# First up projection of a two-block transformer: 512 columns per matmul, two PSUM banks per chunk, a changed order on ScalarE and VectorE

## Chip, cores and metric

The kernel runs on one core of a Trainium2 chip. The metric is the device time of one execution in microseconds (us); the profile is of one further execution. TensorE is the matmul engine, VectorE and ScalarE do the elementwise work, SyncE issues the weight loads. In profile rows they are PE (its weight loads PEld), DVE, ACT and SP.

## What is computed

Two transformer blocks in float32 on 256 tokens of width 1024. The part that matters here is the gated feed-forward layer of the first block:

```python
def swiglu(x, norm_g, w_gate, w_up, w_down):
    h = rms_norm(x, norm_g)
    return (jax.nn.silu(h @ w_gate) * (h @ w_up)) @ w_down
```

D_FF is 2816. The norm's reciprocal root (`rstd`, one number per token) is applied to the results of the projection and not to x, so the matmuls can start before it is known.

## The kernel before

Activations lie with features on the 128 partitions and the 256 tokens along the free axis, x as 8 tiles (KT = 8) of 128 x 256. A float32 product is made of three matmuls in the type fp32r: each operand is split into a high part (a rounded copy, written by ScalarE) and a residue (operand minus high part, by VectorE), and the kernel adds w_hi x_hi, w_hi x_lo and w_lo x_hi. A weight is the stationary operand, 128 x 128; the moving one is a tile of x, 256 columns.

All weights arrive as 172 chunks of 128 x 2048 (1 MB) in one order, through three rotating buffers (U = 3) `raw`, `w_hi`, `w_lo`. SyncE reloads `raw` once `w_lo` of the chunk three before is made. `ahead(name, j, jm)` on ScalarE makes `w_hi` of the chunk j+2 (it waits for the load and for the matmuls of the chunk three before that one); on VectorE it makes `w_lo` of chunk j+2 (it waits for that `w_hi`). TensorE waits for `lo_done` of a chunk before its first matmul.

The first up projection, "up0", is 22 chunks (FT = 22). A chunk holds 128 gate columns and 128 up columns for all 8 tiles of x: 8 x 2 x 3 = 48 matmuls, into the two halves of one PSUM bank. Its outputs rotate over three banks G; TensorE reuses a bank once `evicted` says that VectorE has read it. Moving operand is B, the parts b_hi and b_lo. Banks D0 to D3 take the sums of the down projection that follows, "down0", 11 chunks, and D4 the norm's.

Each engine has its own instruction stream, written out in order, and runs it in that order. `count.each` writes the first three turns and the last one out; the turns between are a loop of three turns per pass. `early` is true in the turns written out. One turn j of up0 before the change:

- ScalarE (`gated_body` at L1130): `ahead`, then Silu of gate_z into gate_act, then `hidden_hi(j-1)`, which waits for `hid_done` and copies hid to hid_hi.
- VectorE (`gated_body` at L1683): multiplies the two halves of the bank by rstd into gate_z and up_z; `gated_hid(j-1)`, the product gate_act times up_z into hid; `hidden_lo(j-2)`, hid's residue; and last `ahead`.

In turn 0 both run `opening`, which makes w_hi and w_lo of chunks 2 and 3 and then rstd; the sum of squares for it is one more matmul behind chunk 1. ScalarE loads the Silu table once before its first Silu and once ahead of the loop. In the profile every Copy, Silu and Square of ScalarE stands under L918, the multiplies under L1329, adds under L1332, subtractions under L1335, matmuls under L499.

Of the kernel before, what the change touches and what calls it, by code (L numbers as in the profile page):

```python
# [23 lines left out]
F32R = mybir.dt.float32r  # L24
# [6 lines left out]
P = 128  # L31
T = 256
TT = T // P
DM = 1024
KT = DM // P
FF = 2816
FT = FF // P
U = 3
# [40 lines left out]
FIRST, COUNT, FIRST_OUT = {}, {}, {}  # L79
# [58 lines left out]
def program(nc, io, out):  # L138
    with ExitStack() as stack:
        place = {"at": (nc.sbuf_base + 31) // 32 * 32}  # L140

        def at(name, offset, shape, dtype=F32):
            return nc.alloc_sbuf_tensor_at(name, [P] + shape, dtype, offset=offset)

        def sb(name, shape, dtype=F32, size=None):
            offset = place["at"]
            nbytes = int(np.prod(shape)) * (1 if dtype == U8 else 4) if size is None else size
            place["at"] = offset + (nbytes + 31) // 32 * 32
            return at(name, offset, shape, dtype)
# [3 lines left out]
        w_hi = sb("w_hi", [U, CHUNK], F32R)  # L153
        w_lo = sb("w_lo", [U, CHUNK], F32R)

        x = sb("x", [KT, T])
        a_hi, a_lo = sb("a_hi", [KT, T], F32R), sb("a_lo", [KT, T], F32R)
        B_AT = place["at"]
        b_hi, b_lo = sb("b_hi", [KT, T], F32R), sb("b_lo", [KT, T], F32R)
        A, B = (a_hi, a_lo), (b_hi, b_lo)  # L160

        sq = sb("sq", [2, 2 * T])
        sq_sum = sb("sq_sum", [2 * T])
# [3 lines left out]
        rstd = sb("rstd", [T])  # L167
# [26 lines left out]
        H = place["at"]  # L194
# [3 lines left out]
        KB = 1024  # L198
# [26 lines left out]
        gate_z = at("gate_z", TR, [U, T])  # L225
        up_z = at("up_z", TR + 3 * KB, [U, T])
        gate_act = at("gate_act", TR + 6 * KB, [U, T])
        hid = at("hid", TR + 9 * KB, [U, T])
        CONV_T = 2 + T
        conv_in = at("conv_in", TR, [U, 2, CONV_T])  # L230
        conv_out = at("conv_out", TR + 6208, [U, 2, T])
# [22 lines left out]
        hy_probs_t = at("hy_probs_t", H + 31 * KB, [4, 512])  # L254
        hy_conv_in = at("hy_conv_in", TR, [4, CONV_T])
        hy_conv = at("hy_conv", TR + 4128, [4, T])
# [28 lines left out]
        G = [stack.enter_context(nc.psum_tensor(f"g{i}", [P, 512], F32)) for i in range(U)]  # L285
        D = [stack.enter_context(nc.psum_tensor(f"d{i}", [P, 512], F32)) for i in range(5)]
# [3 lines left out]
        def sem(name):  # L290
            return stack.enter_context(nc.semaphore(name))
# [3 lines left out]
        hi_done, lo_done = sem("hi_done"), sem("lo_done")  # L295
        piece_loaded = [sem(f"piece_loaded{i}") for i in range(4)]
        piece_hi, piece_lo, got_table = sem("piece_hi"), sem("piece_lo"), sem("got_table")
        chunk_done, evicted = sem("chunk_done"), sem("evicted")
# [3 lines left out]

        x_ready, x_gated = sem("x_ready"), sem("x_gated")
        x_hi_done, x_split = sem("x_hi_done"), sem("x_split")
        sq_done, sq_total, sq_for_pe, att_squared = sem("sq_done"), sem("sq_total"), sem("sq_for_pe"), sem("att_squared")
        mean_done, rough_done = sem("mean_done"), sem("rough_done")

# [4 lines left out]
        gate_done, act_done, tap_done, conv_done = sem("gate_done"), sem("act_done"), sem("tap_done"), sem("conv_done")  # L312
# [19 lines left out]
        act_own, dve_own, pool_own = sem("act_own"), sem("dve_own"), sem("pool_own")  # L332
# [147 lines left out]
        def _(pe):  # L480
            count = Counts(pe)
            due = {}
            free_at = {}
# [6 lines left out]
            def fill(b, last, full, drained):  # L490

                if last is not None:
                    last.then_inc(full, 1)
                due[drained] = due.get(drained, 0) + 1
                free_at[b] = (drained, due[drained])
                return free_at[b]
# [100 lines left out]
            def norm_sum(squares=SQUARES, bank=STAT):  # L597
# [2 lines left out]
                acquire(bank)  # L600
                fill(bank, mm(D[bank][:, 0:T], ones, squares[0][:, 0:T]), full_dve, mean_done)

            def outputs(name, moving):

                def body(j, jm):
                    early = isinstance(j, int)
                    chunk(name, j, jm, moving, fresh=early and j == 0)
                    if early and j == 1:
                        norm_sum()
                count.each(COUNT[name], body)  # L610
# [90 lines left out]
            for b in range(2):  # L701
                pe.wait_ge(sq_for_pe, count.next(sq_for_pe))
                acquire(b)
                for f in range(2):
                    last = mm(D[b][:, f * T:(f + 1) * T], ones, sq[:, b, f * T:(f + 1) * T])
# [9 lines left out]
            for h in range(4):  # L715
                pe.wait_ge(evicted, FIRST_OUT["w_cq"] + h + 1)
                acquire(h)
                for t in range(TT):
                    for d in range(2):
                        last = mm(D[h][:, t * T:(t + 1) * T], q_mem[:, 2 * h + d, t * P:(t + 1) * P], mem_k[:, 2 * h + d, :],  # L720
                                  d == 0, d == 1)
# [15 lines left out]
            for h in range(4):  # L737
# [4 lines left out]
                for d in range(2):  # L742
                    to, v = D[b][:, d * T:(d + 1) * T], slice((2 * h + d) * P, (2 * h + d + 1) * P)
                    mm(to, mem_v[:, 0, v], probs_t[:, h, 0:T], True, False)
                    last = mm(to, mem_v[:, 1, v], probs_t[:, h, T:2 * T], False, True)
# [6 lines left out]


            def ffn(layer, moving):
                outputs(f"up{layer}", moving)

                def body(j, jm):
                    pe.wait_ge(hid_split, count.next(hid_split, 2))
                    chunk_k(f"down{layer}", j, jm, (hid_hi, hid_lo), j * 2)
                count.each(COUNT[f"down{layer}"], body)  # L760

            ffn(0, B)


# [9 lines left out]
            for t in range(TT):  # L774
                tokens = slice(t * P, (t + 1) * P)
                mm(D[3][:, t * 8:(t + 1) * 8], hy_eps[0:1, tokens], ones[0:1, 0:8], t == 0, False)
                for f in range(4):
                    last = mm(D[3][:, t * 8 + 2 * f:t * 8 + 2 * f + 2], hy_rot[:, f, tokens], half_ones[:, 0:P:64], False, True)
# [3 lines left out]
            for t in range(TT):  # L782
                last = turn(D[1][:, t * P:(t + 1) * P], hy[:, 5, t * P:(t + 1) * P])
# [65 lines left out]
            for b in (1, 2):  # L849
                acquire(b)  # L850
                for f in range(2):
                    h = 2 * (b - 1) + f
                    last = mm(D[b][:, f * T:(f + 1) * T], gla_up[0:16, h * P:(h + 1) * P], gla_lr[0:16, :])
# [32 lines left out]
            for b in range(4):  # L886
                acquire(b)
                for f in range(2):
# [4 lines left out]
                    last = mm(to[:, P:T], gla_v[:, 1, v], gla_s[:, 1, b, :], False, True)  # L893
                fill(b, last, full_act, drained_act)
            for pair in range(2):
                acquire(pair)
                for i in range(2):
                    pe.wait_ge(o_squared, count.next(o_squared))
                    for f in range(2):
                        last = mm(D[pair][:, i * T:(i + 1) * T], ones, head_squares(2 * pair + i)[:, f * T:(f + 1) * T],  # L900
                                  f == 0 and i == 0, f == 1)
# [11 lines left out]
        def _(act):  # L913
            count = Counts(act)
# [14 lines left out]
            def ahead(name, j, jm):  # L929
                split_hi(j + (FIRST[name] + AHEAD), (FIRST[name] + jm + AHEAD) % U)  # L930
# [199 lines left out]
            def gated_body(j, jm):  # L1130
                early = isinstance(j, int)
                if early and j == 0:
                    opening("up0")
                elif not early or j > 1:
                    ahead("up0", j, jm)
                act.wait_ge(gate_done, count.next(gate_done))
                fn(gate_act[:, jm, :], gate_z[:, jm, :], ACT.Silu).then_inc(act_done, 1)
                if not isinstance(j, int) or j >= 1:
                    hidden_hi(j - 1, jm + 2, hid)
# [37 lines left out]
            for f in range(KT):  # L1177
                last = fn(x[:, f, :], x[:, f, :], scale=pcol("final_norm_g", f))
# [3 lines left out]
            for t, cols in ((1, slice(P, 3 * P)), (0, slice(0, P))):  # L1182
                act.wait_ge(max_done, count.next(max_done))
                fn(hy_sink[:, t, :], hy_sink[:, t, :], ACT.Exp).then_inc(sink_done, 1)
                for m in range(8):
                    last = fn(hy_scores[:, m, cols], hy_scores[:, m, cols], ACT.Exp, bias=neg_max[:, t, m:m + 1],
                              scale=hy_qscale[:, t, m:m + 1], accum_out=row_sum[:, t, m:m + 1])
# [4 lines left out]
            for f in range(2):  # L1192
                last = fn(hy_conv[:, f, :], hy_conv_in[:, f, 0:T], scale=pcol("hy_conv_w_2", f))
# [131 lines left out]
        def _(dve):  # L1325
            count = Counts(dve)

            def mul(out, a, b):
                return dve.tensor_tensor(out, a, b, ALU.mult)  # L1329

            def add(out, a, b):
                return dve.tensor_tensor(out, a, b, ALU.add)  # L1332
# [15 lines left out]
            def ahead(name, j, jm):  # L1348
                split_lo(j + (FIRST[name] + AHEAD), (FIRST[name] + jm + AHEAD) % U)

            def bank_of(name, j, jm):

                dve.wait_ge(chunk_done, j + (FIRST[name] + 1))
                return as_tiles(G[(FIRST_OUT[name] + jm) % U][:])
# [322 lines left out]

            def gated_hid(j, jm):
                dve.wait_ge(act_done, count.next(act_done))
                dve.wait_ge(evicted, j + (FIRST_OUT["up0"] + 1))  # L1680
                mul(hid[:, jm % U, :], gate_act[:, jm % U, :], up_z[:, jm % U, :]).then_inc(hid_done, count.one(hid_done))

            def gated_body(j, jm):  # L1683
                early = isinstance(j, int)
                if early and j == 0:
                    opening("up0")
                z = bank_of("up0", j, jm)
                mul(gate_z[:, jm, :], z[:, 0, :], rstd[:]).then_inc(gate_done, 1)
                mul(up_z[:, jm, :], z[:, 1, :], rstd[:]).then_inc(evicted, count.one(evicted))
                if not early or j >= 1:  # L1690
                    gated_hid(j - 1, jm + 2)
                if not early or j >= 2:
                    hidden_lo(j - 2, jm + 1, hid)
                if not early or j > 1:
                    ahead("up0", j, jm)

            count.each(FT, gated_body)
            gated_hid(FT - 1, (FT - 1) % U)
# [64 lines left out]
            for t, cols, width in ((1, TILE1, 2 * P), (0, TILE0, P)):  # L1763
# [6 lines left out]
                last = normalise(hy_scores, t, cols, width)  # L1770
# [226 lines left out]
            for b in range(2):  # L1997
                dve.wait_ge(full_dve, count.next(full_dve))
                for f in range(2):
                    h = 2 * b + f  # L2000
                    last = dve.tensor_scalar(gla_z[:, h, :], D[1 + b][:, f * T:(f + 1) * T], pcol("gla_gate_bias_2", h), None, ALU.add)
# [203 lines left out]
```

## Time and profile before

| | us |
|---|---|
| median of 3 runs | 1073.23 (1073.04 to 1073.65) |
| the profiled execution | 1072.69 |
| its span, first to last instruction | 1070.9 |
| TensorE busy | 1063.9 (99%) |
| VectorE busy | 819.6 (77%) |
| ScalarE busy | 645.6 (60%) |

Busy time of a matmul in this profile includes stretches in which the next already runs, so the pace of TensorE is read from start to start. A row of a timeline gives the start from the beginning of the span, the length, the engine, the line, the operation, output and inputs with shapes, how many instructions are merged (x), and in brackets how long the engine sat idle before and what ended it. An instruction's result is there at its start plus its length, and the next one on the same engine may start a little before.

### The profile page before, as it was taken

How to read it: one execution, taken by the hardware profiler on the slowest of the kernel's cores; microseconds unless marked ns; L12 is line 12 of the kernel's file. 1: busy time of each engine (PE TensorE's matmuls, PEld its weight loads, DVE VectorE, ACT ScalarE, POOL GpSimd, SP SyncE). 2: the span in 40 equal slices, each digit the busy share in tenths (PEclk: the TensorE clock that was granted, in tenths of full speed). 3: DMA queues.
4: the chain of work that ended last, by engine and by line, in shares of the span. 5: the costliest groups of instructions: out<-in, count | busy, mean ns of one | idle time of the engine just before them, and what ended most of it. 6: DMA issues, size and time to landing. Idle time of an engine off the chain costs nothing.

```text
span 1070.9 us, 21355 instructions
## 1 busy us (share of the span) xinstructions
PE 1063.9 (99%) x8496; PEld 1037.3 (97%) x8496; DVE 819.6 (77%) x1046; ACT 645.6 (60%) x898; POOL 2.7 (0%) x8
## 2 busy tenths in 40 slices
PE   9999999999999999999999999999999999999998
PEld 8988998999999999999999999999899999999998
DVE  7789876476666746898888885498998778888466
ACT  6666554456444436675787774475547587776453
POOL 0000000000000000000000000000000000000000
PEclk9999999999999999999999999999999999999999
DMA  9952463363545564544555546554332545455631
GB/s 343 232 186 80 163 231 118 119 225 141 196 167 186 197 204 150 188 152 134 188 172 181 196 170 234 194 180 159 127 127 102 198 157 196 175 188 197 229 131 74
DMA packets 30535, 187.00 MB, mean 175 GB/s; under 512 B 3735, under 2 KB 6520, under 8 KB 8840
## 3 DMA queue, kind: packets, MB, share of 16 engines
q1 hardware_dynamic: 29896, 185.05, 49.9%
q10 hardware_dynamic: 576, 1.05, 0.3%
q8 instruction: 47, 0.77, 0.3%
q14 instruction: 16, 0.13, 0.0%
HBM read 183.96 MB, written 1.34 MB: 173 GB/s over the span
## 4 chain that ended last, share of the span: by engine, by line
PE 94%; DMA 3%; DVE 2%; ACT 1%; issue 0%; SPq 0%; DVEq 0%; ACTq 0%
PE g L499 68%; PE d L499 25%; DMA raw<-weights 3%; DVE w_lo L1335 1%; PE d L502 1%; ACT w_hi L918 1%; DVE scores L1339 0%; DVE row_max L1422 0%; DVE qkv L1329 0%; DVE a_lo L1339 0%; DVE b_lo L1335 0%; DVE hy_conv L1339 0%; ACT hy_probs_t L918 0%; DVE hy_conv L1329 0%; ACT hy_att L918 0%
## 5 line engine op out<-in xcount | busy, mean ns | idle before, releaser
L1335 DVE TENSOR_TENSOR w_lo<-raw,w_hi 128x2048 fp32r<-128x2048 f32 (+1 forms) x175 | 389.2, 2226 | 79.0 <-ACT w_hi L918 78.5
L918 ACT ACTIVATE w_hi<-raw 128x2048 fp32r<-128x2048 f32 (+1 forms) x174 | 324.2, 1867 | 122.1 <-PE d L499 85.0
L499 PE MATMUL g<-a_hi,w_hi 128*128 128x256 f32 x1232 | 352.5, 286 | 1.3 <-DVE w_lo L1335 1.3
L499 PE MATMUL g<-a_hi,w_lo 128*128 128x256 f32 x1232 | 348.4, 283 | 0.0
L499 PE MATMUL g<-a_lo,w_hi 128*128 128x256 f32 x1232 | 348.4, 283 | 0.0
L499 PEld LDWEIGHTS g<-a_hi,w_hi 128*128 128x128 f32 x1232 | 236.0, 192 | 4.6 <-DVE w_lo L1335 3.6
L499 PEld LDWEIGHTS g<-a_lo,w_hi 128*128 128x128 f32 x1232 | 236.2, 192 | 0.3
L499 PEld LDWEIGHTS g<-a_hi,w_lo 128*128 128x128 f32 x1232 | 236.1, 192 | 0.0
L499 PE MATMUL g<-b_hi,w_hi 128*128 128x256 f32 x656 | 186.7, 285 | 0.4 <-DVE b_lo L1335 0.4
L499 PE MATMUL g<-b_hi,w_lo 128*128 128x256 f32 x656 | 185.6, 283 | 0.0
L499 PE MATMUL g<-b_lo,w_hi 128*128 128x256 f32 x656 | 185.6, 283 | 0.0
L499 PE MATMUL d<-hid_hi,w_hi 128*128 (+1 forms) x528 | 148.8, 282 | 0.0
L499 PE MATMUL d<-hid_lo,w_hi 128*128 (+1 forms) x528 | 148.6, 281 | 0.0
L499 PE MATMUL d<-hid_hi,w_lo 128*128 (+1 forms) x528 | 148.6, 281 | 0.0
L499 PEld LDWEIGHTS g<-b_hi,w_hi 128*128 128x128 f32 x656 | 125.9, 192 | 0.9 <-DVE b_lo L1335 0.6
L499 PEld LDWEIGHTS g<-b_lo,w_hi 128*128 128x128 f32 x656 | 125.9, 192 | 0.1
L499 PEld LDWEIGHTS g<-b_hi,w_lo 128*128 128x128 f32 x656 | 125.9, 192 | 0.0
L499 PEld LDWEIGHTS d<-hid_hi,w_hi 128*128 128x128 f32 x528 | 99.4, 188 | 0.1
L499 PEld LDWEIGHTS d<-hid_lo,w_hi 128*128 128x128 f32 x528 | 99.4, 188 | 0.0
L499 PEld LDWEIGHTS d<-hid_hi,w_lo 128*128 128x128 f32 x528 | 99.4, 188 | 0.0
L918 ACT ACTIVATE conv_out<-conv_in,par 128x256 f32<-128x256 f32 x88 | 48.1, 594 | 41.3 <-DVE conv_in L1329 41.3
L1329 DVE TENSOR_TENSOR conv_in<-g,rstd 128x512 f32<-128x512 f32 x44 | 30.4, 691 | 14.8 <-PE g L499 14.6
(304 smaller groups left out, 1252.2 us busy)
## 6 DMA issues: line engine op xcount, KB each, us to landing
raw<-weights SPq DMA_DIRECT2D x168, 1024.0 KB, 4.8
bias_tab<-bias_dram SPq DMA_DIRECT2D x8, 192.0 KB, 10.9
x<-x_t ACTq DMA_DIRECT2D x4, 256.0 KB, 5.4
raw<-weights SPq DMA_DIRECT2D x4, 256.0 KB, 6.5
raw<-weights SPq DMA_DIRECT2D x2, 512.0 KB, 7.5
mem_t<-mem_t SPq DMA_DIRECT2D x1, 1024.0 KB, 9.3
out<-x SPq DMA_DIRECT2D x3, 256.0 KB, 2.3
hy_swap<-hy_qk SPq DMA_DIRECT2D x4, 128.0 KB, 6.1
```

Source lines behind the costliest of these rows:

```text
L499: return pe.matmul(out, lhsT, rhs, start=start, stop=stop, skip_group_check=True)
L502: return pe.transpose(out, src, ident[0:n, 0:n])
L918: return act.activation(out, in_, func, **kw)
L1329: return dve.tensor_tensor(out, a, b, ALU.mult)
L1335: return dve.tensor_tensor(out, a, b, ALU.subtract)
```

## The change

The two parts of x's tile k are stored side by side (`b_both`), so that w_hi meets 512 columns, x_hi and x_lo, in one matmul, and w_lo meets x_hi in one of 256. Gate goes to a bank G, up to a bank D of its own; in each bank the upper 256 columns hold w_hi x_lo. ScalarE copies these upper halves to `gated_lo`; VectorE adds them to the lower halves, then multiplies by rstd. On VectorE `ahead` now comes before `gated_hid` and `hidden_lo`. In the opening turns `ahead` of chunk 4 moves to turn 0 on ScalarE and to turn 1 on VectorE. The down projection's first chunk waits until the last up chunks have left D0 to D2.

```diff
-        b_hi, b_lo = sb("b_hi", [KT, T], F32R), sb("b_lo", [KT, T], F32R)
-        A, B = (a_hi, a_lo), (b_hi, b_lo)
+        b_both = sb("b_both", [KT, 2, T], F32R)
+        A, B = (a_hi, a_lo), (b_both[:, :, 0, :], b_both[:, :, 1, :])
...
+        gated_lo = at("gated_lo", H + 44 * KB, [U, 2, T])
...
+            def gated_chunk(j, jm):
+
+                n = j + FIRST_OUT["up0"]
+                slot, ring = (FIRST["up0"] + jm) % U, (FIRST_OUT["up0"] + jm) % U
+                early = isinstance(j, int)
+                pe.wait_ge(lo_done, j + FIRST["up0"] + 1)
+                pe.wait_ge(evicted, n - (U - 1))
+                if early and j < U:
+                    acquire(ring)
+                for k in range(KT):
+                    if early and j == 0:
+                        pe.wait_ge(x_split, count.next(x_split))
+                    for f, bank in enumerate((G[ring], D[ring])):
+                        cols = slice(k * 2 * P + f * P, k * 2 * P + (f + 1) * P)
+                        mm(bank[:], w_hi[:, slot, cols], b_both[:, k, :, :].rearrange("p a t -> p (a t)"), k == 0, False)
+                        last = mm(bank[:, 0:T], w_lo[:, slot, cols], b_both[:, k, 0, :], False, k == KT - 1)
+                last.then_inc(chunk_done, 1)
+                if early and j == 1:
+                    norm_sum()
...
             def ffn(layer, moving):
-                outputs(f"up{layer}", moving)
+                if layer == 0:
+                    count.each(FT, gated_chunk)
+                    for j in range(FT - U, FT):
+                        free_at[(FIRST_OUT["up0"] + j) % U] = (evicted, FIRST_OUT["up0"] + j + 1)
+                else:
+                    outputs(f"up{layer}", moving)
...
                 if early and j == 0:
                     opening("up0")
-                elif not early or j > 1:
+                if not early or j > 2:
                     ahead("up0", j, jm)
+                act.wait_ge(chunk_done, j + (FIRST["up0"] + 1))
+                for bank, f in ((G, 0), (D, 1)):
+                    fn(gated_lo[:, jm, f, :], bank[(FIRST_OUT["up0"] + jm) % U][:, T:2 * T]).then_inc(lo_copied, 1)
+                if early and j == 0:
+                    ahead("up0", 2, 2)
                 act.wait_ge(gate_done, count.next(gate_done))
                 fn(gate_act[:, jm, :], gate_z[:, jm, :], ACT.Silu).then_inc(act_done, 1)
                 if not isinstance(j, int) or j >= 1:
...
             def gated_hid(j, jm):
                 dve.wait_ge(act_done, count.next(act_done))
-                dve.wait_ge(evicted, j + (FIRST_OUT["up0"] + 1))
+                dve.wait_ge(up_scaled, count.next(up_scaled))
                 mul(hid[:, jm % U, :], gate_act[:, jm % U, :], up_z[:, jm % U, :]).then_inc(hid_done, count.one(hid_done))
...
-                z = bank_of("up0", j, jm)
-                mul(gate_z[:, jm, :], z[:, 0, :], rstd[:]).then_inc(gate_done, 1)
-                mul(up_z[:, jm, :], z[:, 1, :], rstd[:]).then_inc(evicted, count.one(evicted))
+                ring = (FIRST_OUT["up0"] + jm) % U
+                dve.wait_ge(lo_copied, count.next(lo_copied))
+                add(gate_z[:, jm, :], G[ring][:, 0:T], gated_lo[:, jm, 0, :]).then_inc(dve_own, count.one(dve_own))
+                dve.wait_ge(lo_copied, count.next(lo_copied))
+                add(up_z[:, jm, :], D[ring][:, 0:T], gated_lo[:, jm, 1, :]).then_inc(evicted, count.one(evicted))
+                dve.wait_ge(dve_own, count.sent[dve_own])
+                mul(gate_z[:, jm, :], gate_z[:, jm, :], rstd[:]).then_inc(gate_done, 1)
+                dve.wait_ge(evicted, j + (FIRST_OUT["up0"] + 1))
+                mul(up_z[:, jm, :], up_z[:, jm, :], rstd[:]).then_inc(up_scaled, 1)
+                if early and j == 1:
+                    ahead("up0", 2, 2)
+                elif not early or j > 2:
+                    ahead("up0", j, jm)
                 if not early or j >= 1:
                     gated_hid(j - 1, jm + 2)
                 if not early or j >= 2:
                     hidden_lo(j - 2, jm + 1, hid)
-                if not early or j > 1:
-                    ahead("up0", j, jm)
```

## Rows read from the trace of the kernel before

**Rows 1.** Busy time by stretch: stretch, length, engines' busy time, granted clock, DMA share, GB/s.

```profile
227.80:354.96 127.16, 127.16 (x1060) 127.11 (x1059) 83.36 (x112) 63.25 (x70) 0.00 (x0) 1.00 0.52 182
...
6.00:9.00 3.00, 2.18 (x14) 1.48 (x12) 2.20 (x6) 2.46 (x6) 0.00 (x0) 1.00 1.04 351
```

**Rows 2.** Waits from 225 to 360: total us, times, longest.

```profile
ACT gate_act L918 <- DVE gate_z L1329: 51.6, 21, 2.8
DVE gate_z L1329 <- PE g L499: 36.3, 20, 1.9
```

**Rows 3.** Timeline of TensorE, first and last matmul of the second up0 chunk.

```profile
233.59 0.28 PE L499 MATMUL g<-b_hi,w_hi 128*128 128x256 f32 x1
...
239.23 0.28 PE L499 MATMUL g<-b_hi,w_lo 128*128 128x256 f32 x1
```

**Rows 4.** Timeline of TensorE, value projection: first and last of nine matmuls.

```profile
33.28 0.39 PE L499 MATMUL g<-w_lo,a_hi 128*128 128x512 f32 x1
...
35.10 0.39 PE L499 MATMUL g<-w_hi,a_hi 128*128 128x512 f32 x1
```

**Rows 5.** Timeline of ScalarE, cross attention: two reads of PSUM and the next instruction.

```profile
204.99 0.66 ACT L918 ACTIVATE a_hi<-d 128x256 fp32r<-128x256 f32 x2 [1.07 <-PE d L499]
205.54 1.92 ACT L918 ACTIVATE w_hi<-raw 128x2048 fp32r<-128x2048 f32 x1
```

**Rows 6.** Timeline of VectorE, one turn of up0's loop.

```profile
343.64 0.42 DVE L1329 TENSOR_TENSOR gate_z<-g,rstd 128x256 f32<-128x256 f32 x1 [1.80 <-PE g L499]
343.99 0.41 DVE L1329 TENSOR_TENSOR up_z<-g,rstd 128x256 f32<-128x256 f32 x1
344.32 0.42 DVE L1329 TENSOR_TENSOR hid<-gate_act,up_z 128x256 f32<-128x256 f32 x1
...
345.30 2.29 DVE L1335 TENSOR_TENSOR w_lo<-raw,w_hi 128x2048 fp32r<-128x2048 f32 x1
```

**Rows 7.** Timeline of ScalarE, the same turn.

```profile
344.11 0.42 ACT L918 ACTIVATE gate_act<-gate_z 128x256 f32<-128x256 f32 x1 [2.77 <-DVE gate_z L1329]
344.86 0.42 ACT L918 ACTIVATE hid_hi<-hid 128x256 f32 x1 [0.34 <-DVE hid L1329]
345.18 1.90 ACT L918 ACTIVATE w_hi<-raw 128x2048 fp32r<-128x2048 f32 x1
```

**Rows 8.** Timeline of VectorE at up0's end: a residue and the next step.

```profile
356.70 2.28 DVE L1335 TENSOR_TENSOR w_lo<-raw,w_hi 128x2048 fp32r<-128x2048 f32 x1
358.90 0.42 DVE L1329 TENSOR_TENSOR hid<-gate_act,up_z 128x256 f32<-128x256 f32 x1
```

**Rows 9.** Timeline of ScalarE in up0's opening.

```profile
240.43 0.42 ACT L918 ACTIVATE rough<-mean_sq 128x256 f32<-128x256 f32 x1 [3.37 <-DVE mean_sq L1376]
240.87 1.28 ACT L918 ACT_TABLE_LOAD   x1
...
244.37 1.90 ACT L918 ACTIVATE w_hi<-raw 128x2048 fp32r<-128x2048 f32 x1
246.19 0.42 ACT L918 ACTIVATE gate_act<-gate_z 128x256 f32<-128x256 f32 x1
```

**Rows 10.** Timeline of ScalarE in the second up projection's opening.

```profile
519.81 0.42 ACT L918 ACTIVATE rough<-mean_sq 128x256 f32<-128x256 f32 x1 [3.37 <-DVE mean_sq L1376]
520.13 1.90 ACT L918 ACTIVATE w_hi<-raw 128x2048 fp32r<-128x2048 f32 x1
```

**Rows 11.** Chain of work from 225 to 360: the norm's matmul.

```profile
239.51 0.43 PE d L499 x2
```

**Rows 12.** Timeline of TensorE: first and thirteenth matmul of the down projection.

```profile
354.96 0.28 PE L499 MATMUL d<-hid_hi,w_hi 128*128 128x256 f32 x1
...
356.39 0.28 PE L499 MATMUL d<-hid_hi,w_hi 128*128 128x256 f32 x1
```

**Rows 13.** Timeline of VectorE, opening: a step that waits for the one before.

```profile
240.88 0.43 DVE L1339 SCALAR_TENSOR_TENSOR newton<-mean_sq,rough 128x256 f32<-128x256 f32 x1 [0.48 <-ACT rough L918]
241.34 0.42 DVE L1329 TENSOR_TENSOR newton<-newton,rough 128x256 f32<-128x256 f32 x1
```

## The prediction before the change ran

> **What bounds the kernel now.** I read the page first, then the busy time by stretch, then the waits, then the timelines of one turn. TensorE is busy 99% of the span, so the only question in the first up projection is whether each matmul finds its operands. It does: from 227.80 to 354.96 TensorE is busy for the whole stretch at a granted clock of 1.00 [rows 1], while VectorE works 83.36 of 127.16 us and ScalarE 63.25. VectorE's evictions wait on TensorE 20 times, 36.3 us in all [rows 2]: VectorE is early, TensorE sets the pace. One chunk is 48 matmuls; the first and last of the second chunk start 5.64 us apart, 47 steps of 120 ns [rows 3], so a chunk takes 5.76 us and the 22 chunks some 127 us.
>
> **TensorE's part of the change.** Three matmuls of 256 columns become one of 512 and one of 256. The columns streamed stay the same; what goes is one start out of three. The value projections show 512 columns, in the same number type: eight steps in 1.82 us, 227.5 ns each [rows 4], against two of 120 ns. So a merge saves 12.5 ns, 16 merges 0.20 us a chunk, which then takes 5.56 us, and 22 chunks 4.4 us. The Trainium skill, page "TensorE: Matmul & The Clock Gate", section "Wait — 56ns, not 53.3ns?", gives a back-to-back matmul a fixed cost of only some 2.5 ns over its columns; by that, as an estimate, the 352 merges save 0.9 us. No row has the two widths alternating, so I keep the gain between 0 and 4.4 us and take 4.4. As the next part shows, it hardly matters.
>
> **The other engines' part.** Each chunk adds two ScalarE copies out of PSUM, and on VectorE two adds where two multiplies stood, then two multiplies more. By busy sums all fits: VectorE has 2.20 us for the weight residue and six short steps of about 0.33, 4.2 us, ScalarE about 3.0, both under 5.56. But the order matters more than the sums. Follow one turn j after the change, with time 0 at the start of ScalarE's first copy:
>
> - Two copies from PSUM start 0.275 us apart and the pair takes 0.66 [rows 5], so the first ends at 0.385, the second at 0.66. A handoff from engine to engine takes 0.05 to 0.12 us: gate_z ends at 344.06 and Silu starts at 344.11, hid ends at 344.74 and hid_hi starts at 344.86 [rows 6, 7]. I take 0.05 here.
> - VectorE's steps of 256 columns follow each other after 0.35 and 0.33 us [rows 6]. The adds start at 0.435 and 0.78, the multiplies at 1.12 and 1.45; the second add, which frees the banks, ends at 1.20.
> - Now the residue of chunk j+2's weights, ahead of the product: start 1.78. It takes 2.29 us, so w_lo is ready at 4.07; the next step can start 2.20 after it [rows 8], at 3.98.
> - There gated_hid(j-1) runs, 0.42 us, to 4.40.
> - ScalarE has meanwhile done its Silu and stands at hidden_hi(j-1), which waits for just that product. It is queued in order, so the next turn's `ahead` (w_hi of chunk j+3) and the next turn's copies stand behind it. hid_hi starts at 4.52, w_hi at 4.84 (0.32 later [rows 7]), and the next copies 1.82 after that (w_hi at 244.37, the next at 246.19 [rows 9]), at 6.66.
>
> So the change closes a ring: copies, adds, multiplies, residue, product, hid_hi, w_hi, copies. One turn of it costs 6.66 us, whatever TensorE does. Before, the product came ahead of the residue: hid starts 0.68 after gate_z and hid_hi 1.22 after it [rows 6, 7], and w_hi was through long before the next chunk ended (ScalarE then waits up to 2.8 us [rows 2]). The ring exceeds the new chunk by 1.10 us and the old one by 0.90. TensorE's wait is then for w_lo: chunk j+2 starts 4.07 after copies j.
>
> **Where the ring starts.** TensorE's two first chunks end 0.40 earlier, so rough, at 240.43 before [rows 9], starts at 240.03. A copy follows it after 0.32 with no table load, as a copy does in the second up projection [rows 10]: 240.35. Then w_hi of chunk 4, moved ahead of the first Silu (start 240.90, 1.90 long), the Silu table, which loads at 240.87 before and takes 1.28 [rows 9], and Silu at 244.12. Copies 1 start at 244.44, and this turn holds a residue, product and hid_hi: copies 2 at 249.3. Turn 2 has no residue (product at 251.1, hid_hi at 251.6 to 252.0), the table load ahead of the loop, again 1.28, runs to 253.3, w_hi of chunk 5 follows, copies 3 start at 255.2, w_lo of chunk 5 is ready at 259.2. TensorE ends chunk 1 at 238.95 instead of 239.35 (239.23 and a step [rows 3]), does the norm's sum in 0.43 [rows 11], and finishes chunks 2, 3 and 4 at 244.9, 250.5 and 256.05: the three w_lo made ahead carry it that far. First stall: 3.2 us.
>
> **The sum.** After that every chunk is held to the ring. 17 more chunk starts (6 to 21, and the down projection's first, whose weights are made in the same loop) lose 1.10 each: 18.7 us. Then a new wait: the down projection takes D0 to D2, and D2 is freed by the eviction of the last chunk. Copies 21 start at 255.2 + 18 x 6.66 = 375.1, the second add is done at 376.3; the down projection starts at 372.5 and comes to D2 after 12 matmuls, 1.43 us [rows 12], at 373.9: 2.4 us. Sum: -4.4 + 3.2 + 18.7 + 2.4 = +19.9 us. The profiled execution took 1072.69 us (span 1070.9 and 1.8 around it), 0.5 under the median of the runs shown; +19.9 gives 1092.6.
>
> What follows stays covered: w_lo of the third down chunk is ready at about 384.5, needed at 386; the rope angles then leave 1.3 us. If that cover is gone it costs 1 or 2 us more. The loads of raw wait for w_lo and so come later with the ring, never ahead of it. The changed layout of b leaves every other step's 256 columns adjacent: nothing.
>
> Bounds of the ring: with handoffs at zero it is 6.49. If both multiplies wait for their predecessors as newton does (0.46 from start to start [rows 13], 0.12 over), and w_hi is late by 0.1 where the loop branches, about 6.95. Over 18 turns that is -3 to +5 us, so the likeliest case alone spans 1089 to 1098.
>
> **The rivals.**
> *No ring, TensorE still sets the pace (faster).* It decides at a turn of 5.56 us: if 1.1 us of my chain overlaps, say because hid_hi does not hold w_hi back, TensorE runs through; the gain is 4.4, less up to 0.5 at D2, 1068.5. For it: the busy sums. Against it: hid_hi waits for hid in 22 turns already, and w_hi starts only after it [rows 7]. 0.08.
> *No ring, and the merge saves little:* the wide matmul next to a narrow one costs two narrow ones. Then 1072 to 1073. 0.02. It needs the first rival's mechanism too; within the ring it would leave 1092 to 1093, since TensorE waits anyway. The Trainium skill's 2.5 ns per matmul would lead here too: some 1072, no change that can be told.
> *TensorE's clock falls.* It would now wait about 1.1 us in each 6.66. In the trace it was busy 2.18 of 3.00 us from 6.00 to 9.00 at a granted 1.00 [rows 1], so short waits did not lower it. If all of chunks 5 to 21 ran at 1.2 in place of 2.4 GHz, a chunk would take 11.1 us, 17 x 4.5 = 76 us more: 1168. 0.03. A single drop at the 3.2 us stall would hide in the ring's slack. The Trainium skill's same page, section "Part 1: The HAM clock gate", says that idling gates the clock to half.
> *A ring of another length*, outside my bounds: below 6.4 (1076 to 1088) 0.05, above 7.0 (1099 and up) 0.03.
>
> **How the numbers follow.** The ring as worked out: 0.79; faster 0.08, same 0.02, clock 0.03, other rings 0.08. The predicted time is the likeliest case's, 1092.6. The range 1087 to 1099 takes in its bounds and the nearest of the other rings, about 0.82; the faster case stays out. A change within 0.2% (2 us) can't be told from none. Faster 0.09, same 0.02, slower 0.89.
>
> **What would show it.** ScalarE's hid_hi waits on VectorE's hid some 2 us in each of 18 turns; TensorE waits on w_lo about 1.1 us in each chunk, 3 us once before chunk 5, and on D2 once; gate_z to gate_z is 6.6 to 6.7 us. The 512-column matmuls step by 227 and the 256-column ones by 120 ns between waits. It is wrong if w_hi of chunk j+3 starts before hid of j-1 ends, or if TensorE has no wait on w_lo in the loop.

## Result and the profile after

The changed kernel takes 1093.64 us, median of four runs (1092.54 to 1095.89), against 1073.44 (1073.04 to 1073.78): the ratio is 1.0192 [1.0179, 1.0204], about 20 us slower. Its profiled execution took 1092.84 us, 20.15 above the one before. Lines have moved: matmuls stand under L501, ScalarE under L945, multiplies under L1361, adds under L1364, subtractions under L1367.

The page of the changed kernel, span and busy time:

```profile
span 1091.0 us, 20812 instructions
PE 1066.7 (98%) x8144; PEld 1019.2 (93%) x8144; DVE 833.8 (76%) x1090; ACT 657.5 (60%) x942; POOL 2.7 (0%) x8
```

Nothing here looks like a new bound: VectorE still works 76% of the span. The waits from 225 to 385 (total us, times, longest), against [rows 2], show it:

```profile
ACT hid_hi L945 <- DVE hid L1361: 51.5, 22, 2.6
DVE gate_z L1364 <- ACT gated_lo L945: 42.3, 21, 3.5
...
PE g L501 <- DVE w_lo L1367: 14.1, 16, 2.9
PE d L501 <- DVE up_z L1364: 2.0, 1, 2.0
```

Before, VectorE's evictions waited for TensorE. Now TensorE waits for the weights' residue, 16 times, VectorE for ScalarE's copies, and ScalarE for VectorE's product. In the loop no engine waits for TensorE any more: ScalarE's wait and VectorE's close a ring beside it, and TensorE waits for what the ring makes. One turn of it, first on ScalarE (start, length, [idle before]; against [rows 7]):

```profile
288.09 0.36 ACT L945 ACTIVATE gated_lo<-g 128x256 f32<-128x256 f32 x1
288.35 0.38 ACT L945 ACTIVATE gated_lo<-d 128x256 f32<-128x256 f32 x1
289.61 0.42 ACT L945 ACTIVATE gate_act<-gate_z 128x256 f32<-128x256 f32 x1 [0.88 <-DVE gate_z L1361]
292.57 0.42 ACT L945 ACTIVATE hid_hi<-hid 128x256 f32 x1 [2.54 <-DVE hid L1361]
292.99 1.92 ACT L945 ACTIVATE w_hi<-raw 128x2048 fp32r<-128x2048 f32 x1
294.81 0.36 ACT L945 ACTIVATE gated_lo<-g 128x256 f32<-128x256 f32 x1
```

and on VectorE (against [rows 6]):

```profile
288.48 0.42 DVE L1364 TENSOR_TENSOR gate_z<-g,gated_lo 128x256 f32<-128x256 f32 x1 [2.00 <-ACT gated_lo L945]
288.83 0.41 DVE L1364 TENSOR_TENSOR up_z<-d,gated_lo 128x256 f32<-128x256 f32 x1
...
289.82 2.28 DVE L1367 TENSOR_TENSOR w_lo<-raw,w_hi 128x2048 fp32r<-128x2048 f32 x1
292.03 0.41 DVE L1361 TENSOR_TENSOR hid<-gate_act,up_z 128x256 f32<-128x256 f32 x1
292.66 0.42 DVE L1367 TENSOR_TENSOR hid_lo<-hid,hid_hi 128x256 f32 x1 [0.22 <-DVE hid L1361]
295.21 0.42 DVE L1364 TENSOR_TENSOR gate_z<-g,gated_lo 128x256 f32<-128x256 f32 x1 [2.12 <-ACT gated_lo L945]
```

ScalarE ends its Silu at 290.03 and stands still until 292.57, because the next instruction of its queue, hid_hi, needs hid, and hid stands behind the 2.28 us residue. The next w_hi starts 0.42 after hid_hi, the next copies 1.82 after that. VectorE idles 2.0 us at a stretch in this turn and ScalarE 2.5, yet in this order the turn can't be shorter. The chain of work from 288 to 296 (start, length, what) runs through the same places and holds no piece of TensorE:

```profile
286.29 1.90 ACT w_hi L945
...
288.83 0.41 DVE up_z L1364
...
289.90 2.20 DVE w_lo L1367
292.11 0.34 DVE hid L1361
...
292.57 0.05 ACT hid_hi L945
...
292.99 0.05 ACT w_hi L945
...
294.81 0.37 ACT gated_lo L945
```

TensorE's timeline, at the fifth chunk's end, in the loop and at the down projection (against [rows 3, 4, 12]):

```profile
255.88 0.28 PE L501 MATMUL d<-b_both,w_lo 128*128 128x256 f32 x1
259.04 0.79 PE L501 MATMUL g<-b_both,w_hi 128*128 128x512 f32 x1 [2.88 <-DVE w_lo L1367]
...
291.27 0.28 PE L501 MATMUL d<-b_both,w_lo 128*128 128x256 f32 x1
292.24 0.49 PE L501 MATMUL g<-b_both,w_hi 128*128 128x512 f32 x1 [0.69 <-DVE w_lo L1367]
...
295.87 0.40 PE L501 MATMUL g<-b_both,w_hi 128*128 128x512 f32 x1
296.10 0.28 PE L501 MATMUL g<-b_both,w_lo 128*128 128x256 f32 x1
296.22 0.40 PE L501 MATMUL d<-b_both,w_hi 128*128 128x512 f32 x1
...
373.38 0.28 PE L501 MATMUL d<-hid_hi,w_lo 128*128 128x256 f32 x1
375.69 0.39 PE L501 MATMUL d<-hid_hi,w_hi 128*128 128x256 f32 x1 [2.03 <-DVE up_z L1364]
```

From start to start, less the step of 0.12 of a narrow matmul, it stops 3.04 us ahead of chunk 5, 0.85 here and up to 1.07 in the loop, and 2.19 at the down projection's thirteenth matmul, which needs D2. A pair of a wide and a narrow matmul steps by 0.23 + 0.12 us.

### The profile page after: what moved, and what is told of

It reads as the page before. It is cut to its first block, busy times and chain, and to the rows that moved or that the text cites. A ratio compares the mean times of both kernels' runs of the same rounds, so it can differ in the third digit from the quotient of the medians.

```text
span 1091.0 us, 20812 instructions
## 1 busy us (share of the span) xinstructions
PE 1066.7 (98%) x8144; PEld 1019.2 (93%) x8144; DVE 833.8 (76%) x1090; ACT 657.5 (60%) x942; POOL 2.7 (0%) x8
## 4 chain that ended last, share of the span: by engine, by line
PE 85%; DVE 7%; ACT 4%; issue 3%; DMA 1%; ACTq 0%; DVEq 0%; SPq 0%
PE g L501 59%; PE d L501 26%; DVE w_lo L1367 4%; ACT w_hi L945 3%; PE d L504 1%; ACT gated_lo L945 1%; DVE hid L1361 1%; DMA raw<-weights 1%; DVE up_z L1364 1%; DVE up_z L1361 0%; DVE gate_z L1361 0%; DVE gate_z L1364 0%; ACT hid_hi L945 0%; ACT L964 0%; ACT L945 0%
## 5 line engine op out<-in xcount | busy, mean ns | idle before, releaser
L1367 DVE TENSOR_TENSOR w_lo<-raw,w_hi 128x2048 fp32r<-128x2048 f32 (+1 forms) x175 | 389.0, 2225 | 77.6 <-ACT w_hi L945 77.1
L945 ACT ACTIVATE w_hi<-raw 128x2048 fp32r<-128x2048 f32 (+1 forms) x174 | 324.1, 1867 | 119.2 <-PE d L501 84.7
L501 PE MATMUL g<-a_hi,w_hi 128*128 128x256 f32 x1232 | 352.5, 286 | 1.7 <-DVE w_lo L1367 1.7
L501 PE MATMUL g<-a_lo,w_hi 128*128 128x256 f32 x1232 | 348.5, 283 | 0.0
L501 PE MATMUL g<-a_hi,w_lo 128*128 128x256 f32 x1232 | 348.4, 283 | 0.0
L501 PEld LDWEIGHTS g<-a_hi,w_hi 128*128 128x128 f32 x1232 | 236.0, 192 | 5.2 <-DVE w_lo L1367 3.2
L501 PEld LDWEIGHTS g<-a_lo,w_hi 128*128 128x128 f32 x1232 | 236.2, 192 | 0.3
L501 PEld LDWEIGHTS g<-a_hi,w_lo 128*128 128x128 f32 x1232 | 236.1, 192 | 0.0
L501 PE MATMUL g<-b_both,w_hi 128*128 128x256 f32 (+1 forms) x784 | 182.7, 312 | 14.5 <-DVE w_lo L1367 14.1
L501 PEld LDWEIGHTS g<-b_both,w_hi 128*128 128x128 f32 x784 | 128.4, 191 | 27.5 <-issue 18.3
L501 PE MATMUL d<-hid_hi,w_hi 128*128 (+1 forms) x528 | 148.9, 282 | 2.8 <-DVE up_z L1364 2.0
L501 PE MATMUL d<-hid_lo,w_hi 128*128 (+1 forms) x528 | 148.6, 281 | 0.0
L501 PE MATMUL d<-hid_hi,w_lo 128*128 (+1 forms) x528 | 148.6, 281 | 0.0
L501 PE MATMUL g<-b_both,w_lo 128*128 128x256 f32 x480 | 135.4, 282 | 0.0
L501 PEld LDWEIGHTS d<-hid_hi,w_hi 128*128 128x128 f32 x528 | 99.4, 188 | 3.3 <-DVE up_z L1364 2.2
L501 PEld LDWEIGHTS d<-hid_lo,w_hi 128*128 128x128 f32 x528 | 99.4, 188 | 0.0
L501 PEld LDWEIGHTS d<-hid_hi,w_lo 128*128 128x128 f32 x528 | 99.4, 188 | 0.0
L501 PEld LDWEIGHTS g<-b_both,w_lo 128*128 128x128 f32 x480 | 91.9, 192 | 0.0
L501 PE MATMUL d<-b_both,w_hi 128*128 128x512 f32 (+1 forms) x208 | 76.1, 381 | 0.0
L945 ACT ACTIVATE conv_out<-conv_in,par 128x256 f32<-128x256 f32 x88 | 48.1, 594 | 41.5 <-DVE conv_in L1361 41.5
L501 PE MATMUL d<-b_both,w_lo 128*128 128x256 f32 x192 | 54.1, 282 | 0.0
L501 PEld LDWEIGHTS d<-b_both,w_hi 128*128 128x128 f32 x208 | 38.3, 190 | 8.0
```

The source lines that it names most:

```text
L501: return pe.matmul(out, lhsT, rhs, start=start, stop=stop, skip_group_check=True)
L945: return act.activation(out, in_, func, **kw)
L1367: return dve.tensor_tensor(out, a, b, ALU.subtract)
```

## Experiments

Theory A, of the prediction: the ring sets the pace, because hid_hi waits in ScalarE's queue for a product that stands behind the residue; take the product out from behind it, or hid_hi out of the way, and the loss is gone. Theory B: it is the amount of work added to VectorE and ScalarE, whatever its place. Theory C: the wide matmul, or the two banks, are slow in themselves. The kernel before took 1073.14 us (median of 27) beside the first four runs and 1073.27 (of 18) beside the other four; the ratios are against these.

**The product first.** VectorE's `ahead` goes behind `gated_hid` and `hidden_lo` again; all else stays as changed.

```diff
-                if early and j == 1:
-                    ahead("up0", 2, 2)
-                elif not early or j > 2:
-                    ahead("up0", j, jm)
                 if not early or j >= 1:
                     gated_hid(j - 1, jm + 2)
                 if not early or j >= 2:
                     hidden_lo(j - 2, jm + 1, hid)
+                if early and j == 1:
+                    ahead("up0", 2, 2)
+                elif not early or j > 2:
+                    ahead("up0", j, jm)
```

> The changed kernel with VectorE's order undone alone: product and hid's residue ahead of the weights' residue. Theory A (ring: ScalarE's hid_hi waits for a product that stands behind the residue, and w_hi and the next copies stand behind hid_hi): a turn then needs copies 0.66, adds and multiplies to 1.78, product to 2.20, hid_hi 2.32, w_hi 2.64 to 4.46, under a chunk of 5.55 to 5.65 us; no wait on w_lo in the loop, only a stall of about 1.7 us before chunk 5 in the opening: 1070 to 1073 us. Theory B (the added copies, adds and multiplies make a turn too long in any order): 1088 to 1094. Theory C (the wide matmuls into two banks are slow by themselves): 1085 or more, with matmul steps above 0.36 us a pair.

Measured: 1074.21 us (1071.37 to 1077.65), ratio 1.0003 [0.9986, 1.002]. The waits from 225 to 385:

```profile
ACT gated_lo L945 <- PE d L501: 20.3, 17, 4.7
ACT hid_hi L945 <- DVE hid L1361: 9.7, 22, 2.7
...
PE g L501 <- DVE w_lo L1367: 3.0, 1, 3.0
```

ScalarE's copies wait for TensorE, as VectorE's evictions did before, and a turn is 5.55 us: with the same added work the ring is gone. That refutes B. The median is above what A expected, for a stop that I had mis-sized: TensorE still stops 3.2 us before chunk 5 (from start to start), where I had put 1.7. ScalarE's w_hi of chunk 5 starts 1.1 us earlier than in the change, where it starts at 253.07, but product and hid's residue now stand ahead of w_lo, which starts as late as there (256.62):

```profile
251.96 1.92 ACT L945 ACTIVATE w_hi<-raw 128x2048 fp32r<-128x2048 f32 x1
...
256.53 2.28 DVE L1367 TENSOR_TENSOR w_lo<-raw,w_hi 128x2048 fp32r<-128x2048 f32 x1
```

And after the stop the clock was low. Windows of the same execution (stretch, length, PE, PEld, DVE, ACT, POOL busy, granted clock, DMA share, GB/s):

```profile
259.00:262.00 3.00, 3.00 (x9) 2.60 (x10) 2.77 (x7) 1.80 (x3) 0.00 (x0) 0.50 0.63 197
262.00:265.00 3.00, 3.00 (x11) 2.52 (x10) 1.34 (x1) 0.83 (x1) 0.00 (x0) 0.52 0.56 178
```

At half clock, 1.2 GHz, for 6 us, chunk 5 took from 258.94 to 267.3, some 2.8 us over its 5.55. Here TensorE sets the pace, so this is lost. Five of the ten executions had a mean granted clock of 1.0 and took 1071.37 to 1073.82 us; the profiled one took 1076.21, with a second fall of the clock from 444 to 450 (0.80 and 0.63 in two windows of 3 us).

**hid_hi one turn later.** The residue stays first; ScalarE copies hid of j-2 in turn j, which is long done.

```diff
-                if not isinstance(j, int) or j >= 1:
-                    hidden_hi(j - 1, jm + 2, hid)
+                if not isinstance(j, int) or j >= 2:
+                    hidden_hi(j - 2, jm + 1, hid)
...
+            hidden_hi(FT - 2, (FT - 2) % U, hid)
```

> The changed kernel with its VectorE order kept, and ScalarE's hid_hi taken one turn later (j-2 in place of j-1), so that it finds its product done. Theory A: the ring is open though the residue still stands ahead of the product; gate_z to gate_z 5.55 to 5.65 us, hid_hi waits next to nothing in the loop, opening stall about 0.5 us; 1069 to 1072. Theory B: nothing is gained, 1090 to 1094. A theory that VectorE's order alone costs the time (w_lo early, product late): also 1090 to 1094.

Measured: 1072.72 us (1070.44 to 1074.5), ratio 0.9997 [0.9984, 1.0009]. hid_hi's wait has gone from every turn but two, and ScalarE waits for TensorE:

```profile
ACT gated_lo L945 <- PE d L501: 26.8, 17, 1.6
...
ACT hid_hi L945 <- DVE hid L1362: 2.6, 2, 2.1
...
PE g L501 <- DVE w_lo L1368: 1.7, 1, 1.7
```

So the same order with the ring opened at its other link costs nothing: A again. The stop before chunk 5 was 1.8 us from start to start where I expected 0.5, and a turn was 5.65 to 5.66 us: a pair of matmuls took 0.353 us in this execution, 0.347 in the one above.

**The order alone, in the kernel before.** There `ahead` is put ahead of `gated_hid`, with no copies to close the ring.

```diff
+                if not early or j > 1:
+                    ahead("up0", j, jm)
                 if not early or j >= 1:
                     gated_hid(j - 1, jm + 2)
                 if not early or j >= 2:
                     hidden_lo(j - 2, jm + 1, hid)
-                if not early or j > 1:
-                    ahead("up0", j, jm)
```

> The kernel before with one part of the change: VectorE's weight residue ahead of product and hid's residue, nothing else. Theory A: the loop of residue, product, hid_hi, w_hi, residue is there too but without copies, adds and multiplies: 2.20 + 0.42 + 0.12 + 0.32 + 1.90 + 0.05 = 5.0 us, under the chunk's 5.76, so 1073.4 within 1 us. A theory that the order costs by itself: 1080 or more.

Measured: 1072.34 us (1071.77 to 1073.61), ratio 0.9997 [0.9987, 1.0006]. Its waits from 225 to 370:

```profile
ACT hid_hi L918 <- DVE hid L1329: 51.3, 22, 2.6
DVE gate_z L1329 <- PE g L499: 35.7, 20, 1.9
```

The first row is that of the changed kernel almost to the digit, 51.3 against 51.5 us, and costs nothing: VectorE still waits for TensorE, since the eviction needs nothing of ScalarE. A long wait is no loss by itself; the copies that stand behind it are what turned it into one.

**TensorE's part alone.** The copies and adds are left out, and with them the term w_hi x_lo; the matmuls are those of the change, VectorE multiplies the lower halves out of the banks, in the old order.

```diff
-                act.wait_ge(chunk_done, j + (FIRST["up0"] + 1))
-                for bank, f in ((G, 0), (D, 1)):
-                    fn(gated_lo[:, jm, f, :], bank[(FIRST_OUT["up0"] + jm) % U][:, T:2 * T]).then_inc(lo_copied, 1)
...
-                add(gate_z[:, jm, :], G[ring][:, 0:T], gated_lo[:, jm, 0, :]).then_inc(dve_own, count.one(dve_own))
+                mul(gate_z[:, jm, :], G[ring][:, 0:T], rstd[:]).then_inc(gate_done, 1)
```

> TensorE's part of the change alone: 512-column matmuls into two banks, but VectorE multiplies the lower halves straight out of PSUM, no copies and no adds, and its order is that of before. It leaves w_hi times x_lo out of the sum. TensorE should set the pace without a stall: pairs of 0.347 to 0.354 us where three matmuls took 0.360, so 22 chunks gain 2.3 to 4.7 us: 1068.7 to 1071.1. Theory C: 1080 or more, or pairs above 0.36 us.

Measured: 1068.62 us (1067.41 to 1070.77), ratio 0.9952 [0.9938, 0.9967]. In the profiled execution the pairs step by 0.347 us with no stop from chunk to chunk. The wide matmuls are worth 4.5 us, so C falls.

**Work off the ring and on it.** Two multiplies of 256 columns, of use to nobody, are added to each turn of the changed kernel: once behind `hidden_lo`, once ahead of the residue.

```diff
+                for i in range(2):
+                    mul(sq[:, 1, i * T:(i + 1) * T], gated_lo[:, jm, i, :], rstd[:])
```

Behind `hidden_lo`:

> The changed kernel with two more VectorE multiplies of 128 x 256 in each turn (results unused) at the end of the turn, behind hid's residue, where VectorE idles 2.0 us. Theory A: they are off the ring, the time stays 1093.6 within 2 us. Theory B (the amount of work in a turn sets its length): 0.67 us in each of 22 turns, 1106 to 1108.

Ahead of the residue:

> The same two multiplies between the scaling by rstd and the weights' residue. Theory A: they lengthen the ring by 0.67 us in 18 to 19 turns, 12 to 13 us, 1105 to 1107. If the ring were not what sets the pace, they would vanish in VectorE's 2.0 us of idle time: 1093 to 1095.

Measured: 1095.61 us (1094.37 to 1097.34), ratio 1.0212 [1.0196, 1.0228], off the ring; 1107.18 (1105.14 to 1108.56), ratio 1.0317 [1.0302, 1.0333], on it. Two turns' starts, off the ring:

```profile
301.63 0.42 DVE L1364 TENSOR_TENSOR gate_z<-g,gated_lo 128x256 f32<-128x256 f32 x1 [1.32 <-ACT gated_lo L945]
...
308.25 0.42 DVE L1364 TENSOR_TENSOR gate_z<-g,gated_lo 128x256 f32<-128x256 f32 x1 [1.23 <-ACT gated_lo L945]
```

and on it:

```profile
299.59 0.42 DVE L1364 TENSOR_TENSOR gate_z<-g,gated_lo 128x256 f32<-128x256 f32 x1 [2.12 <-ACT gated_lo L945]
...
306.88 0.42 DVE L1364 TENSOR_TENSOR gate_z<-g,gated_lo 128x256 f32<-128x256 f32 x1 [1.99 <-ACT gated_lo L945]
```

Off the ring the work eats VectorE's idle time (1.32 us left of 2.00) and the turn stays at 6.62; on it the turn is 7.29, longer by just the two steps of 0.33, and VectorE's idle time is unchanged. By the last add the profiled execution with the work on the ring is 12.4 us behind the changed kernel's (387.66 against 375.22), the one with the work off the ring not at all (375.05): in this stage the same work costs 12.4 us or nothing, by its place alone. By the medians the differences are 13.5 and 2 us. In the profiled executions, each the slowest of its four, what goes beyond the last add came further on, where TensorE's clock fell and the changed kernel's stayed at 1.00. Off the ring:

```profile
376.00:379.00 3.00, 3.00 (x19) 3.00 (x18) 2.90 (x4) 0.55 (x2) 0.00 (x0) 0.62 0.05 19
...
468.00:471.00 3.00, 3.00 (x16) 3.00 (x16) 2.96 (x4) 3.00 (x6) 0.00 (x0) 0.50 0.27 55
```

**The w_hi copy moved up.** The first experiment left the opening's stop. Here ScalarE makes w_hi of chunk j+3 right behind the copies of turn j, ahead of Silu; first on top of "the product first", then on top of "hid_hi one turn later".

```diff
-                if not early or j > 2:
-                    ahead("up0", j, jm)
                 act.wait_ge(chunk_done, j + (FIRST["up0"] + 1))
...
-                if early and j == 0:
-                    ahead("up0", 2, 2)
+                if not early or 1 <= j < FT - 1:
+                    ahead("up0", j + 1, (jm + 1) % U)
```

The product first, w_hi earlier:

> The kernel of e1 (product ahead of the weights' residue on VectorE), with ScalarE's w_hi of chunk j+3 made right behind the copies of turn j instead of at the head of turn j+1. In the opening w_hi of chunk 5 is then made ahead of the loop's table load. Theory A and the reading that e1 lost the rest in its opening (3.0 us before chunk 5 and the half clock after it): w_lo of chunk 5 is ready at about 256.2, the stall is under 0.5 us, the clock stays full, and the time is that of TensorE's part alone, 1068.5 to 1070.5. If e1's rest is lost in the loop instead, 1073 to 1075 as e1.

hid_hi later, w_hi earlier:

> The kernel of e2 (weights' residue first, hid_hi one turn later) with the same earlier w_hi. No ring and no opening stall: 1068 to 1071 under theory A; 1072 to 1073 as e2 if its 1.7 us stall is not what it still lacked.

Measured: 1070.59 us (1069.21 to 1072.85), ratio 0.9976 [0.9967, 0.9986], and 1069.67 (1068.28 to 1070.49), ratio 0.9969 [0.9959, 0.998]. The first leaves 0.7 us of the stop (from start to start); in the second chunk 5 follows without one:

```profile
255.65 0.28 PE L501 MATMUL d<-b_both,w_lo 128*128 128x256 f32 x1
255.76 0.39 PE L501 MATMUL g<-b_both,w_hi 128*128 128x512 f32 x1
```

The second beats both kernels: 3.6 us under the one before, 24 under the change, with the same merged matmuls and the same copies and adds. What it lacks to TensorE's part alone is 1 us, less than the executions of one kernel differ by.

## Why the prediction held, and where it was off

- *TensorE's gain.* Forecast 12.5 ns a merge, 4.4 us in all; alone it measured 4.5 (1073.14, the kernel before in that job, less 1068.62). By the Trainium skill's 2.5 ns a matmul, page "TensorE: Matmul & The Clock Gate", section "Wait — 56ns, not 53.3ns?", the estimate was 0.9; the measurement decides against it for this pair of shapes, loaded weights each time.
- *The ring.* Forecast 6.66 us a turn; first adds run from 255.28 to 374.88, 18 turns of 6.644. Link by link in the turn shown, counted from the first copy at 288.09: first add 0.39 (forecast 0.435), residue 1.73 (1.78), product 3.94 (3.98), hid_hi 4.48 (4.52), w_hi 4.90 (4.84), next copies 6.72 (6.66). This is the longest of the three turns of a loop pass, which run 6.62, 6.60, 6.73: the 0.1 by which w_hi is late at the branch stood among the bounds, and it is in one turn of three. Both of A's links are shown by experiment, each opened alone.
- *The opening.* Copies of turns 0 to 3 were forecast at 240.35, 244.44, 249.3, 255.2 and came at 240.34, 244.43, 249.14, 254.89; the stop before chunk 5 was 3.04 us, forecast 3.2. The table load and the moved w_hi were rightly placed. My expectations of the first two experiments failed at this very place: I took the stop there to shrink further with the ring opened. But in both w_hi of chunk 5 still stands behind hid_hi and the table load on ScalarE (251.96 and 251.94), and copies 3 behind it, for which VectorE waits ahead of w_lo. With w_hi moved up, copies 3 came at 251.05 and not at 253.78, and the stop fell from 3.2 to 0.7. Of the ranges that A gave, only that of the last experiment held strictly: the first two were missed by 1.2 and 0.7 us, the other five by less than 0.2.
- *The mis-sized terms.* The stall per chunk was forecast at 1.10 and measured 0.85 to 1.07, mean 0.92 over the last 15: the chunks took 0.1 to 0.2 us more than the 5.56 reckoned (most pairs step by 0.353, and the first after a stop by a little more), which does not matter while the ring holds, as the sum of both is its turn. With 0.68 before chunk 7 and none before chunk 6 the stops add up to 14.5 us, where the term was 18.7. The down projection began at 372.00 and not 372.5, and waited 2.19 us for D2, not 2.4: at its thirteenth matmul the kernel was 19.30 us late [rows 12], forecast 19.9. By the second up projection's `rough` it was 19.39 late [rows 10], at the end 20.15. So some 0.7 us was lost behind the changed stage, which I had not in the sum and whose cause I didn't trace; the agreement of 1092.6 with 1092.84 is in part luck, as these two errors cancel.
- *The clock.* Forecast: a single drop at the opening's stop would hide in the ring's slack. It came, in these windows of the changed kernel, of which the last is in the loop:

```profile
256.10:259.00 2.90, 0.06 (x1) 0.00 (x0) 2.90 (x4) 0.42 (x1) 0.00 (x0) 0.93 0.00 0
259.00:262.00 3.00, 2.96 (x9) 2.58 (x10) 0.76 (x3) 2.61 (x4) 0.00 (x0) 0.50 0.61 197
262.00:265.00 3.00, 3.00 (x18) 2.63 (x18) 3.00 (x5) 0.57 (x2) 0.00 (x0) 1.00 0.36 153
320.00:345.00 25.00, 22.56 (x124) 18.61 (x122) 16.43 (x26) 12.10 (x19) 0.00 (x0) 1.00 0.47 165
```

  At 259 to 262 half the matmuls get done, and chunk 5 takes 7.0 us (259.04 to 266.05); chunk 6 follows without a stop and chunk 7 after one of 0.68, while the ring's turns at that place are 6.63 and 6.61 us, like all others. The waits of 1 us a turn left the clock at 1.00, so the rival with the clock down in the whole loop fell. One of the four executions had a mean granted clock of 1.0 and took 1092.54, only 0.3 under the profiled one, so the fall at the stop cost next to nothing, as forecast.
- *The rivals.* "No ring" falls by the turn of 6.64 us; with hid_hi moved TensorE did run through the loop as that rival said. "The merge saves little" falls by the same turn, and by the 4.5 us of TensorE's part alone. A ring of another length falls too, as 6.64 lies within the bounds.

## What to carry to other kernels

Before you reorder engines' queues, write the waits as a cycle and add up the steps around it: here VectorE had 4.2 and ScalarE 3.0 us of work in a turn of 5.56, and the cycle through both still took 6.64. If a new step makes one engine's early work depend on another's, look at what stands behind each waiting instruction of an in-order queue, and move either the awaited step forward or the waiting one a turn back. A wait that was free can become the bound without growing by a tenth of a microsecond.

## What the runs showed of the hardware

A wide and a narrow matmul in turn took 0.347 us a pair in some executions and 0.353 in another, with both values in the changed kernel, one value through a whole chunk; what sets it stays open. The difference is 0.1 us a chunk, 2 us over the projection.

After a stop of 3.04 us the granted clock was 0.50 for about 3 us in the changed kernel, after 3.2 us for 6 in "the product first"; after a stop of 1.8 ("hid_hi one turn later") it stayed at 1.00. The length of the stop alone does not decide. With work off the ring TensorE stopped 3.03 us before chunk 5 (starts at 255.67 and 258.82, less 0.12) and the clock stayed at 1.00:

```profile
258.80:261.00 2.20, 2.18 (x12) 1.92 (x13) 1.32 (x4) 1.83 (x2) 0.00 (x0) 1.00 0.37 101
```

In the same execution it fell to 0.62 in the window from 376, behind a stop of 2.18 us for D2, where the changed kernel's stayed at 1.00 after one of 2.19. The Trainium skill's page "TensorE: Matmul & The Clock Gate", section "Part 1: The HAM clock gate", says that idleness halves the clock; the rows with a fall after a stop agree, and the two stops without one, of 3.03 and 2.19 us, don't show it.

The clock also fell with no stop ahead of it: in the run with work off the ring it was 1.00 from 440 to 465, with TensorE busy without a gap, and 0.50 from 468 to 471, in a stage where the changed kernel did 27 matmuls in 3 us and this one 16. Just before, from 463.43, TensorE had done only matmuls of 8 and 2 columns. At these same matmuls or just behind them the clock fell in the profiled executions of "the product first", "TensorE's part alone", "the product first, w_hi earlier" and the work on the ring, and in those of the two kernels and the other three experiments it didn't. The stretches from 376 and from 465 account for some 4 us of the 4.5 by which the span with work off the ring exceeds the changed kernel's (12 and 26 matmuls fewer than at 1.00, 0.11 us each). Why it falls in some executions and not in others stays open.

It spreads the times of every kernel: of the 27 executions of the kernel before beside the first four runs, the eleven with a mean granted clock of 1.0 took 1071.58 to 1072.45 us and the sixteen with less 1072.97 to 1076.20. So a difference of 1 us between two medians can be one of clock and not of kernel.
